# Key bias of the forgetting heads carried by the low-query product, keys staged in SBUF by DMA

**Trace summary.** The page is one execution under the profiler, slowest core; times in us unless marked ns, Lnnn a source line. Parts: engine busy times, 40 slices in busy tenths (PEclk is TensorE's granted clock), DMA queues, the critical chain, the costliest instruction groups (busy, mean ns, idle before and its releaser), DMA issues.

```text
span 376.5 us, 5260 instructions; the slowest of 8 cores (373.6 to 376.5 us)
## 1 busy us (share of the span) xinstructions
PE 355.6 (94%) x1906; PEld 298.7 (79%) x1906; DVE 295.4 (78%) x358; ACT 251.0 (67%) x366; POOL 59.4 (16%) x60
## 2 busy tenths in 40 slices
PE   5899989999999979999999998988999999999993
PEld 5799988788889879987887786866787788888872
DVE  3726724676677788777889999999989998899993
ACT  2558624626636877867766986764888677777771
POOL 1458600000231330000233024000210000000001
PEclk9899999999999999999899999999999999999998
DMA  6989820850251895657868999999999999999601
GB/s 175 315 288 333 306 93 0 230 162 24 96 180 65 236 291 171 171 174 216 223 225 270 332 334 312 333 326 334 330 323 329 323 341 326 329 333 312 232 1 56
DMA packets 25817, 88.93 MB, mean 236 GB/s; under 512 B 3512, under 2 KB 3768, under 8 KB 25784
## 3 DMA queue, kind: packets, MB, share of 16 engines
q1 hardware_dynamic: 24496, 84.90, 70.4%
q10 hardware_dynamic: 1296, 3.71, 3.5%
HBM read 88.07 MB, written 0.52 MB: 235 GB/s over the span
## 4 chain that ended last, share of the span: by engine, by line
PE 67%; DVE 20%; issue 5%; DMA 4%; ACT 2%; POOL 1%; SPq 0%; DVEq 0%; POOLq 0%; ACTq 0%
DVE w_lo L1041 11%; PE acc L1511 8%; PE acc L1505 8%; PE acc L1508 7%; PE acc L400 5%; PE acc L402 5%; PE acc L401 5%; PE turn_ps L1611 3%; PE wide L1488 3%; PE wide L1487 3%; PE wide L1493 3%; DMA x_in<-in_x_blocks 3%; DMA raw<-in_weights 2%; PE pv_ps L1455 2%; PE acc L1560 2%
## 5 line engine op out<-in xcount | busy, mean ns | idle before, releaser
L1041 DVE TENSOR_TENSOR w_lo<-raw,w_hi 128x1024 fp32r<-128x1024 f32 x54 | 65.4, 1228 | 10.1 <-ACT w_hi L818 9.5
L1041 DVE TENSOR_TENSOR w_lo<-raw_keys,w_hi 128x1024 fp32r<-128x1024 f32 x49 | 63.2, 1312 | 4.5 <-ACT w_hi L818 3.8
L818 ACT ACTIVATE w_hi<-raw 128x1024 fp32r<-128x1024 f32 x56 | 57.4, 1054 | 0.3 <-DMA raw<-in_weights 0.2
L818 ACT ACTIVATE w_hi<-raw_keys 128x1024 fp32r<-128x1024 f32 x50 | 51.1, 1052 | 1.0 <-PE acc L1511 1.0
L1041 DVE TENSOR_TENSOR w_lo<-raw_heads,w_hi 128x1024 fp32r<-128x1024 f32 x24 | 28.2, 1220 | 1.3 <-ACT w_hi L818 1.0
L1505 PE MATMUL acc<-w_hi,hT_hi 128*128 128x512 f32 x88 | 28.6, 406 | 0.0
L1511 PE MATMUL acc<-w_lo,hT_hi 128*128 128x512 f32 x88 | 27.6, 394 | 0.0
L1508 PE MATMUL acc<-w_hi,hT_lo 128*128 128x512 f32 x84 | 26.4, 396 | 0.0
L400 PE MATMUL acc<-xg,w_hi 128*128 128x512 f32 x64 | 25.5, 399 | 0.0
L401 PE MATMUL acc<-xg,w_hi 128*128 128x512 f32 x64 | 25.1, 393 | 0.0
L402 PE MATMUL acc<-xg,w_lo 128*128 128x512 f32 x64 | 25.1, 393 | 0.0
(11 more groups left out here) (263 smaller groups left out, 887.6 us busy)
## 6 DMA issues: line engine op xcount, KB each, us to landing
raw<-in_weights SPq DMA_DIRECT2D x56, 512.0 KB, 8.6
raw_keys<-in_weights SPq DMA_DIRECT2D x50, 512.0 KB, 14.3
raw_heads<-in_weights SPq DMA_DIRECT2D x24, 512.0 KB, 14.9
raw_tail<-in_weights SPq DMA_DIRECT2D x10, 512.0 KB, 14.4
raw<-in_x_rows SPq DMA_DIRECT2D x8, 512.0 KB, 13.4
x_in<-in_x_blocks SPq DMA_DIRECT2D x5, 512.0 KB, 14.7
x_in<-in_x_blocks SPq DMA_DIRECT2D x6, 256.0 KB, 10.1
gates<-in_b_branch ACTq DMA_DIRECT2D x3, 512.0 KB, 8.5
```

Of the source, the lines that this page charges most:

```text
L818: act.activation(out, in_, ACT.Copy).then_inc(signal, 1)
L1041: dve.tensor_tensor(out, whole, f32(high), ALU.subtract).then_inc(signal, 1)
```

**Starting point.**

| | us |
|---|---|
| time, median of three runs | 379.27 (378.56 to 389.16) |
| the profiled execution's own time | 378.26 |
| its span, slowest core | 376.5 (cores 373.6 to 376.5) |
| PE busy | 355.6 (94%) |
| DVE busy | 295.4 (78%) |
| ACT busy | 251.0 (67%) |
| mean rate of all DMA | 236 GB/s |

**Task.**

```python
def fox_attention(q, k, v, logf):          # 8 heads of 64, 1024 keys
    cum = jnp.cumsum(logf, axis=1)
    cum_k = cum.transpose(0, 2, 1)
    ...
    sc = jnp.einsum('bqhd,bkhd->bhqk', qi, k).astype(jnp.float32) * scale
    bias = cqi[..., :, None] - cum_k[:, :, None, :]
    mask = kpos[None, :] <= qpos[:, None]
    sc = jnp.where(mask[None, None], sc + bias, -jnp.inf)
    p = jax.nn.softmax(sc, axis=-1)
    return jnp.einsum('bhqk,bkhd->bqhd', p.astype(v.dtype), v)
```

**Change tried.** The selector moves into the half of `fq_lo` that was zero, and the key bias into the same half of a new right-hand operand (`even_side`, `odd_side`), so that the low-query matmul adds the bias and the third matmul goes. The high keys that this matmul also needs are copied from `fk` into that operand by a DMA of 64 x 1,024 floats for each head, issued by ScalarE two units ahead; one more such copy takes the bias rows to the even side. Heads run in the order 1, 0, 3, 2, ... The first maximum stands ahead of a weight split, and one split of unit 0 is made one unit later.

```diff
@@ plan: order of heads, staging steps, splits
-UNITS = [("fox", h) for h in range(HEADS)] + [("swa", kv) for kv in range(2)] + [("mem", 0)]
+FOX_ORDER = (1, 0, 3, 2, 5, 4, 7, 6)
+UNITS = [("fox", h) for h in FOX_ORDER] + [("swa", kv) for kv in range(2)] + [("mem", 0)]
...
+                if (b, h) == (3, 1):
+                    self.refill(w, lag=0)
                 self.add("k_keep", b, h, g)
                 if (b, h) == (0, 1):
                     self.turn("fq")
-            self.refill(w, lag=0)
+                if (b, h) == (1, 0):
+                    self.add("stage", 0)
+            if b < 3:
+                self.refill(w, lag=0)
...
         self.add("x_read")
+        self.add("stage_bias")
+        self.add("stage", 1)
         for t in range(2):
             self.add("mem", t)
...
-        self.put_all(self.pieces_of("skv", "skv", 2, lambda g, w: [("skv_keep", g, w)]))
+        window, last_window = self.pieces_of("skv", "skv", 2, lambda g, w: [("skv_keep", g, w)])
+        self.put(window)
+        self.put(last_window, lag=None)
@@ plan: one attention unit
             self.add("exp", u)
+            if u + 2 < HEADS:
+                self.add("stage", u + 2)
             self.add("norm", u)
             self.fill()
             self.add("scale", u)
 
         self.add("score", u)
         self.add("max", u)
+        if u == 0:
+            self.fill()
...
-            self.put(piece, lag=REFILL_LAG if u >= EARLY_UNITS or n < len(pieces) - 1 else None)
+            self.put(piece, lag=REFILL_LAG if u >= EARLY_UNITS or n < min(len(pieces) - 1, 2) else None)
@@ SBUF: even_side takes the place of rstd_rows
-    rstd_rows = sb("rstd_rows", [P, S], on=queries)
-    key_bias = sb("key_bias", [P, S], F32R, on=queries)
-    sel = sb("sel", [P, HEADS], F32R, on=queries)
+    norm_rows = ExitStack()
+    rstd_rows = sb("rstd_rows", [P, S], on=norm_rows)
+    norm_rows.close()
+
+    even_side = sb("even_side", [P, S], F32R, on=queries)
+    odd_side = sb("odd_side", [P, S], F32R, on=queries)
...
+    mem_rows = k_raw[:, 1, 0:N_MEM]
@@ ScalarE: the staging DMAs
+            if kind == "stage_bias":
+
+                act.wait_ge(bias_ready, 1)
+                act.wait_ge(k_hi_done, 8)
+                act.wait_ge(k_lo_done, 8)
+                act.wait_ge(mem_scaled, 2)
+                act.dma_start(f32(even_side[HD:2 * HD, :]), f32(odd_side[0:HD, :])).then_inc(even_bias, 16)
+            elif kind == "stage":
+                u, = a
+                n = UNITS[u][1]
+                own = slice(HD * (n % 2), HD * (n % 2 + 1))
+                act.wait_ge(k_hi_done, 2 * (n // 2) + 2)
+                if u == 0:
+                    act.wait_ge(bias_cleared, 1)
+                if u >= 2:
+                    act.wait_ge(scored, u - 1)
+                act.dma_start(f32((even_side, odd_side)[n % 2][own, :]), f32(fk[own, n, :])).then_inc(staged[n % 2], 16)
...
-                copy(key_bias[0:HEADS, :], f_z[:], bias_hi_done)
+                copy(odd_side[0:HEADS, :], f_z[:], bias_hi_done)
@@ VectorE: selector rows in the low query; bias rows; memory keys through one half of k_raw
-        dve.memset(f32(fq_lo[:]), 0.0)
...
+                    for odd in range(2):
+                        other = slice(HD * (1 - odd), HD * (2 - odd))
+                        dve.tensor_copy(fq_lo[other, odd::2, :],
+                                        const("sel")[other, odd::2].unsqueeze(2).to_broadcast([HD, HEADS // 2, P]))
...
-                low(key_bias[32:32 + HEADS, :], f_z[:], key_bias[0:HEADS, :], bias_ready)
+                low(odd_side[32:32 + HEADS, :], f_z[:], odd_side[0:HEADS, :], bias_ready)
...
+                if pair:
+                    dve.wait_ge(km_lo_done, pair)
+                dve.tensor_tensor(k_raw[:, 0, :].rearrange("p (a n) -> p a n", a=2),
@@ TensorE: scores of a fox head
-                if n == 0:
+                if u == 0:
                     pe.wait_ge(turn_lo, made("fq"))
-                    pe.wait_ge(k_lo_done, 8)
                     pe.wait_ge(bias_ready, 1)
                     pe.wait_ge(v_kept, kept_blocks(NB - 1))
-                    pe.wait_ge(ready, 5)
+                    pe.wait_ge(ready, 4)
+                pe.wait_ge(k_lo_done, 2 * (n // 2) + 2)
+                pe.wait_ge(staged[n % 2], 16 * (u // 2 + 1))
+                if u == 1:
+                    pe.wait_ge(even_bias, 16)
+                side = (even_side, odd_side)[n % 2]
                 for h in range(2):
                     cut = slice(HALF * h, HALF * (h + 1))
 
                     pe.matmul(wide[:, h, :], fq_hi[:, n, :], fk[:, n, cut], start=True, stop=False)
-                    pe.matmul(wide[:, h, :], fq_lo[:, n, :], fk[:, n, cut], start=False, stop=False)
-
-                    mm = pe.matmul(wide[:, h, :], sel[:, n:n + 1].to_broadcast([P, P]), key_bias[:, cut], start=False, stop=(h == 0))
+                    mm = pe.matmul(wide[:, h, :], fq_lo[:, n, :], side[:, cut], start=False, stop=(h == 0))
                 mm = pe.matmul(wide[:, 1, HALF - P:HALF], ident_r[:], tri_r[:], start=False, stop=True)
```

More of the change, by code:

```diff
@@ L416, in build_program @@
     heads_places = [RAW_SLOTS + HEADS + n for n in range(len(HEADS_FROM))]
-    opened = {("w", w): RAW_SLOTS + head for head, w in enumerate(KEYS_FROM)}
+    opened = {("w", w): RAW_SLOTS + head for head, w in zip(FOX_ORDER, KEYS_FROM)}
     opened.update({("w", w): at for w, at in zip(HEADS_FROM, heads_places)})
@@ L568, in build_program @@
     rows_done = sem("rows_done")
-    flog_loaded, wf_hi_done, wf_ready = sem("flog_loaded"), sem("wf_hi_done"), sem("wf_ready")
-    v_kept, z_kept, f_turned = (sem(n) for n in ("v_kept", "z_kept", "f_turned"))
+    wf_hi_done, wf_ready = sem("wf_hi_done"), sem("wf_ready")
+    staged, even_bias = [sem("staged_even"), sem("staged_odd")], sem("even_bias")
+    flog_loaded, v_kept, z_kept, f_turned = (sem(n) for n in ("flog_loaded", "v_kept", "z_kept", "f_turned"))
     gate_act, gate_dve = sem("forget_act"), sem("forget_dve")
@@ L804, in _ @@
             elif slots[n] >= RAW_SLOTS:
-                sp.wait_ge(scored, slots[n] - RAW_SLOTS + 1)
+                sp.wait_ge(scored, FOX_ORDER.index(slots[n] - RAW_SLOTS) + 1)
             source = {"w": d["weights"], "x_nat": d["x_rows"], "mem_t": d["mem_blocks"], "mem_nat": d["mem_rows"]}[kind]
@@ L827, in _ @@
         for kind, *a in steps:
-            if kind == "split":
+            if kind == "stage_bias":
[14 more added lines that the diff above has]
+                act.dma_start(f32((even_side, odd_side)[n % 2][own, :]), f32(fk[own, n, :])).then_inc(staged[n % 2], 16)
+            elif kind == "split":
                 w, = a
@@ L854, in _ @@
                     copy(band_r[:], const_early("band")[:, ::CHUNK], ready)
-                    copy(sel[:], const("sel"), ready)
             elif kind == "v_keep":
@@ L996, in _ @@
                 act.wait_ge(rows_done, 3)
-                copy(rstd_rows[:, 0:N_MEM], acc[:, g % ACC, 0:N_MEM], acc_freed[g % ACC])
+                act.wait_ge(k_lo_done, 8)
+                copy(mem_rows, acc[:, g % ACC, 0:N_MEM], acc_freed[g % ACC])
             elif kind == "memk_keep":
@@ L1000, in _ @@
                 act.wait_ge(*freed(g))
-                copy(km_hi[:, 2 * pair:2 * pair + 2, :].rearrange("p a n -> p (a n)"), k_raw[:, pair, :], km_hi_done)
+                copy(km_hi[:, 2 * pair:2 * pair + 2, :].rearrange("p a n -> p (a n)"), k_raw[:, 0, :], km_hi_done)
             elif kind == "memv_keep":
@@ L1054, in _ @@
         dve.memset(f_nat[:], 0.0)
-        dve.memset(f32(key_bias[:]), 0.0).then_inc(bias_cleared, 1)
-        dve.memset(f32(fq_lo[:]), 0.0)
+        dve.memset(f32(odd_side[:]), 0.0).then_inc(bias_cleared, 1)
         for kind, *a in steps:
@@ L1075, in _ @@
                     dve.wait_ge(early_loaded, 16)
+                    dve.wait_ge(small_loaded, 16)
+                    for odd in range(2):
+                        other = slice(HD * (1 - odd), HD * (2 - odd))
+                        dve.tensor_copy(fq_lo[other, odd::2, :],
+                                        const("sel")[other, odd::2].unsqueeze(2).to_broadcast([HD, HEADS // 2, P]))
                     dve.wait_ge(sinks_loaded, 16)
@@ L1231, in _ @@
                 dve.wait_ge(*freed(plan.mem_rows))
-                dve.tensor_tensor(k_raw[:, pair, :].rearrange("p (a n) -> p a n", a=2),
+                if pair:
+                    dve.wait_ge(km_lo_done, pair)
+                dve.tensor_tensor(k_raw[:, 0, :].rearrange("p (a n) -> p a n", a=2),
                                   bank(g).rearrange("p (a n) -> p a n", a=2),
-                                  rstd_rows[:, 0:N_MEM].unsqueeze(1).to_broadcast([P, 2, N_MEM]), ALU.mult)\
+                                  mem_rows.unsqueeze(1).to_broadcast([P, 2, N_MEM]), ALU.mult)\
                     .then_inc(acc_freed[g % ACC], 1)
@@ L1237, in _ @@
                 cut = slice(2 * pair, 2 * pair + 2)
```

(4 more changed lines are left out.)

**Estimate beforehand.** The prediction took TensorE to set the pace in the eight global heads, with a ceiling of about 4.5 us. Its sum, 379.0 - 3.7 - 0.8 + 1.0, gave about 375.5 us, range 372.5 to 378.8.

**After the run.** Slower: a run takes 0.62% more time than it did.

| | before | changed |
|---|---|---|
| median of 12 runs each, us | 378.44 | 380.68 |
| the profiled execution's own time | 378.26 | 381.31 |
| its span, slowest core | 376.5 | 379.5 |
| PE busy | 355.6 | 356.1 |

The ratio of the changed kernel to the kernel before is 1.0062, with a 95% interval of 1.0039 to 1.0085: slower by 0.6%.

What follows compares the result with a forecast made beforehand.

Steps and rivals of the forecast that it cites:

- The sum began at 379.0: Starting time of the forecast sum: 379.0 us for the kernel before, from which the gains were subtracted.
- Removed: sixteen matmuls of 0.23 us, 3.7 us in all.: Eight global heads on TensorE: two bias matmuls per head go, each taking 0.23 us of PE, 3.7 us in all.
- 1.16 us of idle PE ahead of unit 2: PE's idle wait for the exponential before unit 2; a shorter chain was to win 0.8 us of it.
- The maximum ahead of a split and the later split gain 0.8 us.: Chain to the exponential in the heads: both moves shorten it, with 0.8 us of PE's 1.16 us idle counted as gained.
- Issues and waits on ScalarE cost some tenths, in an engine with room.: ScalarE during the heads: issues and waits for the nine copies cost some tenths each, with room in the engine.
- The copies land in 3 to 5 us, nearly all in time.: Copies of 256 KB during the heads: estimated 3 to 5 us, against roughly 6 us available, so nearly all in time.
- late copies as the strongest way to a slower kernel: Copies 1.2 us late in eight units, weight pieces slowed: 9.6 us waits, about 384 us; slower by over 2%: 0.04.
- 1 us is lost behind the heads.: After the heads, where DVE, then PE beside busy DMA engines set the pace: 1 us of the gain is taken off.

**Why the prediction was wrong.**

**The outcome and its cause.** 375.5 us were predicted, faster by 1%, and 380.68 were measured, a ratio of 1.0062 (1.0039 to 1.0085). (The sum began at 379.0; the kernel before measured 378.44, which is not what made it miss.) The main cause is not the new matmul nor the bytes of the copies but ScalarE standing still. It waits for the low halves of the last keys before it issues the copy of the bias rows, ahead of the split of the memory rows into halves, while a weight split put ahead of the last step that makes keys makes exactly those low halves 2.3 us later. The memory split comes 4.1 us later against the first scores, the weight splits behind it on ScalarE 3.4, TensorE idles 0.3 and 1.5 us for a weight split in unit 0, and the step from the scores of unit 0 to those of unit 1 grows from 7.09 to 9.21 us. With the bias copy and the copy next to it issued behind the memory splits, and nothing else changed, the eight heads took 48.48 us from first to last scores instead of 52.03 (49.41 before the change), and the kernel 377.46 and 377.72 us, beside 378.46 of the kernel before. With only that early split put back the heads took 49.25 us, and the step 7.40. The reordered splits without any copy kept that step at 7.17 us. So each half costs a few tenths or nothing, and the two together cost 2.1 us in this step, more than the 1.9 that the removed matmuls save. A second term is the lower clock told below, about 1.2 us.

**"Removed: sixteen matmuls of 0.23 us, 3.7 us in all."** The price of one was right: from unit 3 on each step between scores is 0.46 to 0.50 us shorter. The step that failed is counting it in all eight units. It showed in four steps, 1.9 us; the matmuls of unit 7 fall behind the last of these steps, where 0.3 us is gained. In units 0 to 2 a chain through ScalarE and VectorE ends last. With the two copies issued behind the memory splits, TensorE waited 0.3 and 0.8 us for the exponential ahead of units 1 and 2, 0.2 for its scaling and 2.2 for `sk_lo`, the low half of the sliding-window keys, 3.5 us together on core 6 where it had waited 1.9 before the change (core 1): what three units save in matmuls, 1.4 us, went into waiting with it. The trace of before showed the chain with 1.16 us of idle PE ahead of unit 2, and I read it as a wait to be won instead of as a sign that PE does not set the pace there. In the best variants the heads took 0.9 us less than before from first to last scores, not 3.7.

**"The maximum ahead of a split and the later split gain 0.8 us."** It failed. The reordered splits and maximum alone, with the old matmuls and no copies, made the eight heads 0.3 us longer (49.70 against 49.41). The split made one unit later takes 0.94 us off one step (6.63 to 5.69) and adds 1.15 to the next (8.19 to 9.34); undone in the kernel with the two copies issued behind the memory splits, it moved the same amount back (6.15 and 9.33 against 7.29 and 8.17) with the median of the sum unchanged. The maximum was not tested by itself; in the changed kernel it takes up to 1.2 us of VectorE ahead of the low part that TensorE waits 1.5 us for. With the later split, two splits stand on ScalarE between the second exponential and its scaling, and `sk_hi` behind them, and their low parts (from 137.84) and a maximum (140.37) stand on VectorE ahead of `sk_lo`. Timeline of the changed kernel, core 4 (start us, duration, instruction, idle ahead and what ended it):

```profile
136.76 2.00 ACT L837 ACTIVATE w_hi<-raw 128x1024 fp32r<-128x1024 f32 x2
...
138.66 1.14 ACT L976 ACTIVATE prob<-prob,inv 128x1024 f32<-128x1024 f32 x1
...
139.69 0.37 ACT L837 ACTIVATE sk_hi<-turn_ps 128x256 fp32r<-128x256 f32 x1
...
141.68 0.41 DVE L1077 TENSOR_TENSOR sk_lo<-turn_ps,sk_hi 128x256 fp32r<-128x256 f32 x1
...
142.15 1.25 PE L1656 MATMUL turn_ps<-small,prob 128*128 128x128 f32 x8 [2.20 <-DVE sk_lo L1077]
```

**"Issues and waits on ScalarE cost some tenths, in an engine with room."** This is the step whose failure turned the sign. The share of busy time was right (about 80% of the window), and it said nothing about the order: in the changed kernel one wait in ScalarE's list, for VectorE's last low keys, kept it idle for 1.6 us, the two issues behind it took 1.1 more, and the memory split started only then. The prediction did not name the weight split moved ahead of the last key keep at all, nor followed what the copy of the bias rows waits for.

**"The copies land in 3 to 5 us, nearly all in time."** Half right. In the changed kernel they took 2.9 to 9.4 us to land, and on four of eight cores the scores of unit 2 waited 0.7 to 1.3 us for one. The prediction named late copies as the strongest way to a slower kernel, and it is not what happened: with six of the nine copies left out, all orders kept, the kernel was still at 1.0050 (1.0032 to 1.0068), with the long step at 9.21 us as before. With the splits back in their old order and all copies kept, however, one copy was up to 4.3 us late on a core, so the margin is small.

**"1 us is lost behind the heads."** Not so: from the first score matmul of unit 7 to the end it took 206.32 us before and 206.00 after, so nothing of what the heads lost was made up there beyond 0.3 us, and nothing was added. The window from 230 to 300 us, which the step read as one where PE sets the pace, has VectorE the busier of the two (67.6 us against 65.7).

**The clock.** PE's idle time in the first units has a second price. On six of the eight cores the granted clock of the changed kernel falls to the lower level, 1.2 GHz, around the step from unit 2 to 3, which then takes 10.2 to 10.8 us; on the other two (8.3 and 9.3) it does not in that step, and there the heads take 50.8 us instead of 52.0. Windows of core 4 (us, busy PE, PEld, DVE, ACT, POOL; clock, DMA share, GB/s):

```profile
125.00:130.00 5.00, 3.14 (x13) 1.95 (x12) 4.97 (x8) 4.97 (x8) 2.60 (x4) 0.98 0.51 85
130.00:135.00 5.00, 5.00 (x26) 4.39 (x27) 2.84 (x4) 4.10 (x7) 1.31 (x1) 0.68 0.98 328
...
140.00:145.00 5.00, 2.85 (x17) 2.67 (x18) 4.56 (x9) 3.09 (x7) 0.00 (x0) 0.84 1.01 311
145.00:150.00 5.00, 5.00 (x34) 4.82 (x33) 2.18 (x4) 3.13 (x6) 0.00 (x0) 0.82 0.73 226
```

Twice PE is busy for only about 3 of 5 us, and the clock is at 0.68 and 0.82 in the windows behind. The Trainium skill's page "TensorE: Matmul & The Clock Gate" (section "What's actually happening") says that the gate follows how busy the engine has recently been; this trace agrees. But the same waits are not always followed by a fall: core 6 waited 1.5 and 2.2 us as well, and its clock is at 1.00 up to 180 us. A fall is not always a loss either. The first one shown, found on two more cores too, costs nothing up to the scores of unit 2: the two steps take 9.47 and 6.14 us on core 4 and 9.21 and 6.40 on core 6, 15.61 both. The kernel before has such a fall too, on four cores, but behind the heads, at a mean clock of 0.94 from 160 to 190 us on core 1. So, as an estimate from the two groups of cores, about 1.2 us of the 2.6 that the heads lost is clock. Whether the 0.3 us gained behind the heads is clock or the two matmuls of unit 7 is open.

**What stays open.** The kernel with the two copies issued behind the memory splits has two comparable times, 0.2 and 0.3% under the one of the kernel before, and no interval; that variant with the later split undone is at 0.9994 (0.9966 to 1.0021). Whether the idea as such gains anything measurable was not settled, only that it does not gain 1%. How much of the loss the maximum put ahead of a weight split carries is open too, and why the reordered splits alone were once at 378.54 and once at 380.91 us.

**What to carry to other kernels.**

A DMA issued from a compute engine brings its waits into that engine's list: put it behind the work that does not need what it waits for, and check what else the change makes late among the things it waits for. Count a removed matmul only in the units where nothing else ends the wait ahead of TensorE's next work; an idle gap in front of a unit is a warning that PE's savings there go into waiting, as they did here in units 0 to 2. The split that was made one unit later here gave 0.94 us in one step and took 1.15 in the next, so follow a moved piece of work one unit further before calling it a gain.

**What the runs showed of the hardware.**

An SBUF-to-SBUF copy of 64 rows of 4 KB, 256 KB in all, took from 2.9 to 9.4 us to land in the changed kernel (10.8 at worst with all splits in their old order) and 0.47 to 0.61 us of ScalarE's queue to issue. In the changed kernel, core 4, the copies issued at 121.69 and 122.20, when the DMA engines had been nearly idle, took 2.9 and 3.7 us; those issued at 128.32, 135.72 and 143.61, around the stretch from 130 to 145 us in which the DMA share is 0.98 to 1.02, took 7.5, 7.8 and 6.9, though the weight pieces are issued from another engine (SyncE). The Trainium skill says in "DMA: Bandwidth & Descriptors" (section "Issuing engines are not separate DMA queues"): transfers started by any engine run on the same DMA engines and interleave. These landings agree with it. On the same core an issue beside an ACTIVATE (at 135.72, within one that runs from 135.65 to 136.77) left no gap behind that ACTIVATE; the two issues that stood with their wait ahead of one did, with 2.77 us of idle ScalarE on this core and 1.69 us (core 1) where the early split had been put back.
